# Layer 1's gated convolution product in two column pairs, with stick-breaking scores ahead and heads in pairs

## What was changed

The gate and the value are made for columns 0 and 1 first (both weights, high parts for all, then the tokens' low part, then the weights' low part), then for columns 2 and 3; the convolution starts after the first pair. The unit transposes of the memory keys go behind the first products. The ring of high parts gets a fourth place. The low part of a's second piece goes from VectorE to GpSimd. The transposes for the convolution state move from behind the value product to behind the memory values, and their stores from GpSimd's queue to SyncE's. Scores of heads 0 to 3 and the layernorm's sums go within the value product, those of heads 4 to 7 behind it, in banks that are held. ScalarE and VectorE take heads 4 to 7 together, so that functions of one table stand together, and TensorE's products with v go in pairs. The samples' groups take Abs, Exp, Ln in pairs.

```diff
+            for m in "ga":
+                for q in range(2):
+                    pe.wait_ge(*at("w_hi", m, 1, q))
...
+                    for i in range(2):
+                        if q == 0:
+                            phase_banks[m, i] = open_bank(m, i)
+                        for kk in range(4 * q, 4 * q + 4):
+                            gated_product(m, i, kk, 0, 0)
...
+            for m in "ga":
+                for i in range(2):
+                    for kk in range(KD):
+                        gated_product(m, i, kk, 1, 0)
             for t in range(2):
                 unit_transpose(UNIT["mk", 1, t])
-            for q in range(2):
-                phase(("g", 1), q, xs, channels_of("g"), None, tokens_hi_waits(3, q), tokens_lo_waits(3, q))
...
-            for q in range(2):
-                phase(("a", 1), q, xs, channels_of("a"))
...
+            for m in "ga":
+                for q in range(2):
+                    pe.wait_ge(*lo_ready((m, 1), q))
+                for i in range(2):
+                    for kk in range(KD):
+                        ins = gated_product(m, i, kk, 0, 1)
+                    ins.then_inc(full[phase_banks[m, i]], 1)
...
+                for i in range(2, NCH):
+                    phase_banks[m, i] = open_bank(m, i)
+                    for kk in range(KD):
+                        for xa, wa in ((0, 0), (1, 0), (0, 1)):
+                            ins = gated_product(m, i, kk, xa, wa)
...
-            phase(("v", 1), 0, xs, rows_of("v", 1), range(TILES))
...
             for hd in range(2):
                 stick_scores(hd)
+            phase(("v", 1), 0, xs, rows_of("v", 1), range(TILES))
+            for hd in range(2, 4):
+                stick_scores(hd)
+            layernorm_sums()
             phase(("v", 1), 1, xs, rows_of("v", 1), range(TILES))
...
+            layernorm_squares()
+            for hd in range(4, NH):
+                stick_scores(hd)
             self_attention(1)
...
-                weight_lo(("cv", 1), 0)
-                weight_lo(("cv", 1), 1)
-                weight_lo(("q", 1), 0)
+                weight_lo(("a", 1), 1)
...
                     taps_product(0)
+                    weight_lo(("cv", 1), 0)
+                    weight_lo(("cv", 1), 1)
+                    weight_lo(("q", 1), 0)
...
-                log1p(1)
-                for pair in range(NH // 2):
-                    weights(pair)
...
+                act.wait_ge(*at("conv", "sums"))
+                stick_exps((2, 3))
+                stick_logs((2, 3))
...
+                weights(0)
+                weights(1)
                 new_values(1)
+                stick_exps(range(4, NH))
+                head_out(1, 0)
+                stick_logs(range(4, NH))
...
+                weights(2)
+                for hd in (4, 5):
+                    head_weights(1, hd)
+                weights(3)
...
+            for c in range(2):
+                gated(c)
...
+                    if (c0, j) == SAMPLE_SUMS[0]:
+                        for c in range(2, NCH):
+                            gated(c)
```

More of the change, by code:

```diff
@@ L169, in hold, with keep @@
         self.held.add(b)
+    def keep(self, *key):
+        self.held.add(self.table[key][0])
     def drop(self, *key):
@@ L264, in decoder_step @@
         PT_t = sb("PT", 1024)
-        stick_S = [gain[:, 512 * i:512 * i + 384] for i in range(2)] + [hTbuf[:, 384 * i:384 * i + 384] for i in (2, 3)]
+        stick_S = [gain[:, 512 * i:512 * i + 384] for i in range(2)] + [big[:, 10240 + 384 * i:10624 + 384 * i] for i in range(2)]
         stick_L = [big[:, 14336 + 384 * i:14336 + 384 * i + 384] for i in range(4)]
-        stick_P = [Pr_t[:, 0:384], Pr_t[:, 512:896], hTbuf[:, 1536:1920], hTbuf[:, 1920:2304]]
+        stick_P = [Pr_t[:, 0:384], Pr_t[:, 512:896]] + [big[:, 11008 + 384 * i:11392 + 384 * i] for i in range(2)]
         S = [S_t[:, 0:320], S_t[:, 320:640]]
@@ L435, in taken, with unit_rows @@
             return free[b], use
+        def unit_rows(u):
+            rows = ROWS[UNITS[u][2]]
+            return (osam[0] if UNITS[u] == ("k", 1, 2) else nbuf[u % 2])[0:rows, :]
         def view(ap, offset, dims):
@@ L486, in hi_piece @@
         def hi_piece(key, q):
-            o_ = HI_RING[key[1]][hi_index(key, q) % 3]
+            o_ = HI_RING[key[1]][hi_index(key, q)]
             return big_r[:, o_:o_ + PIECE]
@@ L501, in hi_free, with state_stores @@
         def hi_free(key, q):
-            i = hi_index(key, q) - 3
-            if i < 0:
-                return None
-            old = (HI_SLOTS[key[1]][i // 2], key[1])
-            return at("w_used", *old) if i % 2 == 0 else banks.of(*releases.get(old, ("fl",)))
+            ring, n = HI_RING[key[1]], hi_index(key, q)
+            earlier = [i for i in range(n) if ring[i] == ring[n]]
+            if not earlier:
+                return None
+            old = (HI_SLOTS[key[1]][earlier[-1] // 2], key[1])
+            if earlier[-1] % 2 == 0 and old not in (("g", 1), ("a", 1)):
+                return at("w_used", *old)
+            return banks.of(*releases.get(old, ("fl",)))
         def lo_ready(key, q):
             return at("w_lo" if ("w_lo", *key, q) in marks.known else "w_lo_pool", *key, q)
+        def state_stores(queue, l, name, nbuf_, src):
+            queue.dma_start(o[name + "_s"][0, :, 0:nbuf_ - NS], a[src][0, :, NS:nbuf_]) \
+                .then_inc(*sets(("state_out", "conv_state_out")[l], l, by=16))
+            queue.wait_ge(*taken("pst" if l == 0 else "cst", "p"))
+            queue.dma_start(o[name + "_p"][0, 0], PT[0][P - nbuf_:P, :]).then_inc(*sets(("state_out", "conv_state_out")[l], l, by=16))
+            queue.wait_ge(*taken("pst" if l == 0 else "cst", "s"))
+            for b in range(NB):
+                queue.dma_start(o[name + "_s"][0, b, nbuf_ - NS:nbuf_], PT[1][b * NS:(b + 1) * NS, :]) \
+                    .then_inc(*sets(("state_out", "conv_state_out")[l], l, by=16))
         block = ctx.enter_context(nc.Block())
@@ L661, in stick_scores @@
                 c = hd // 2
[L662 to L667, removed]
+                b = open_bank("s", 1, hd)
+                if hd >= 4:
+                    banks.keep("s", 1, hd)
                 for qt in range(2):
@@ L714, in prompt_scores, with prompt_weights @@
                     ins.then_inc(full[b], 1)
-            def prompt_values(l, hd, between):
+            def prompt_weights(l, hd):
                 probs = Pr[hd % 2] if l == 0 else stick_P[hd % 4]
@@ L725, in prompt_values @@
                 ins.then_inc(full[b], 1)
-                between()
+            def prompt_values(l, hd):
                 pe.wait_ge(*taken("pt", l, hd))
@@ L835, in self_attention @@
                     prompt_scores(l, 1)
-                else:
-                    for hd in range(2):
-                        banks.drop("s", 1, hd)
                 for hd in range(NH):
@@ L841, in self_attention @@
                         prompt_scores(l, hd + 2)
[L842 to L849, removed]
+                    prompt_weights(l, hd)
+                    cache_transpose(stage, 0, hd)
+                    if l == 0:
+                        prompt_values(l, hd)
+                    elif hd % 2:
+                        prompt_values(l, hd - 1)
+                        prompt_values(l, hd)
+                        if hd == 3:
+                            layernorm_spread()
+                        if hd < 4:
+                            for later in (hd + 3, hd + 4):
+                                banks.drop("s", 1, later)
                 for hf in range(2):
@@ L1110, in _, with gated_product @@
                 phase(("ck", 1), q, memT, rows_of("mk", 1), range(2), memory_hi_waits(1, q), memory_lo_waits(1, q))
+            for t in range(2):
+                banks.keep("z", "mk", 1, t)
             for t in range(TILES):
                 tokens_to_channels(3, t)
+            gated_w = {m: [[p_.rearrange("p (k n) -> p k n", k=KD // 2) for p_ in (piece((m, 1), 0), piece((m, 1), 1))]
+                           for piece in (hi_piece, lo_piece)] for m in "ga"}
+            def gated_product(m, i, kk, xa, wa):
+                return mm(bank[phase_banks[m, i]][:, 0:T], gated_w[m][wa][kk // 4][:, kk % 4, i * P:(i + 1) * P], xs[xa][kk],
+                          start=(kk, xa, wa) == (0, 0, 0), stop=(kk, wa) == (KD - 1, 1))
+            for m in "ga":
+                for q in range(2):
+                    pe.wait_ge(*at("w_hi", m, 1, q))
+                    if m == "g":
+                        for w_ in tokens_hi_waits(3, q):
+                            pe.wait_ge(*w_)
+                    for i in range(2):
[4 more added lines that the diff above has]
+            for q in range(2):
+                for w_ in tokens_lo_waits(3, q):
+                    pe.wait_ge(*w_)
+            for m in "ga":
+                for i in range(2):
+                    for kk in range(KD):
```

(190 more changed lines are left out.)

17 lines of the change are left out of this document (5 added, 12 removed).

## What the kernel has to compute

```python
def odd_mixer(h, ...):
    z = h @ w_in                                   # 1024 -> 5 * 512
    a, g, q, k, v = jnp.split(z, ..., axis=-1)     # a: value, g: gate
    y_c, conv_state = conv_module(a, g, ...)       # a * sigmoid(g), causal conv of width 31,
                                                   # layernorm over channels, silu
    y_d = stick_breaking_attention(q, k_all, v_all, ...)   # 8 heads of 64, log1p(exp) and sums along the keys
    return jnp.concatenate([y_c, y_d], axis=-1) @ w_out, (k, v, conv_state)
...
x = x + cross_attention(...)
x = x + moe_swiglu(...)                            # 8 experts, top 2
```

## Where the time went without the edit

| | |
|---|---|
| median of 3 runs | 1884.66 us (1882.15 to 1891.64) |
| profiled execution, its time | 1885.83 us |
| its span | 1884.0 us |
| TensorE busy | 1789.3 us (95%) |
| VectorE busy | 1291.0 us (69%) |
| ScalarE busy | 1083.9 us (58%) |
| GpSimd busy | 173.8 us (9%) |

### Its profile

The page is one execution under the profiler, slowest core; times in us unless marked ns, Lnnn a source line. Parts: engine busy times, 40 slices in busy tenths (PEclk is TensorE's granted clock), DMA queues, the critical chain, the costliest instruction groups (busy, mean ns, idle before and its releaser), DMA issues.

```text
span 1884.0 us, 23805 instructions
## 1 busy us (share of the span) xinstructions
PE 1789.3 (95%) x8733; PEld 1418.8 (75%) x8733; DVE 1291.0 (69%) x1241; ACT 1083.9 (58%) x1070; POOL 173.8 (9%) x169
## 2 busy tenths in 40 slices
PE   7988998999998987999899999999999999999997
PEld 6776454999996965454688888888888888888876
DVE  5533254544436794343689888898888988898797
ACT  5433333332214457532677777777787787777674
POOL 4220010000002850010100000000000000000010
PEclk9989999999998998999899999999999999999999
DMA  9542326644425542427499999999999999999995
GB/s 307 175 157 62 123 79 223 197 138 134 156 95 206 193 152 84 132 86 253 186 390 367 386 389 363 396 373 379 390 364 396 373 380 393 363 394 380 373 377 209
DMA packets 237137, 497.88 MB, mean 264 GB/s; under 512 B 15074, under 2 KB 46962, under 8 KB 237053
## 3 DMA queue, kind: packets, MB, share of 16 engines
q1 hardware_dynamic: 224029, 479.11, 70.8%
q0 software_dynamic: 4544, 13.57, 2.0%
q10 hardware_dynamic: 8496, 4.33, 0.8%
HBM read 480.46 MB, written 17.35 MB: 264 GB/s over the span
## 4 chain that ended last, share of the span: by engine, by line
PE 56%; DVE 3%; DMA 1%; ACT 1%; issue 1%; POOL 0%; SPq 0%; DVEq 0%; ACTq 0%; POOLq 0%
PE bank L1193 46%; PE bank L562 3%; PE bank L1271 1%; DMA small_ring<-in_we_down 1%; PE bank L657 1%; DMA big<-in_we_down 1%; PE bank L803 0%; DVE small_ring_r L3138 0%; DVE big_r L3138 0%; PE bank L747 0%; PE bank L1232 0%; PE bank L1249 0%; PE bank L1219 0%; PE bank L732 0%; PE bank L552 0%
## 5 line engine op out<-in xcount | busy, mean ns | idle before, releaser
L1806 ACT ACTIVATE big_r<-small_ring 128x2048 fp32r<-128x2048 f32 x248 | 471.0, 1915 | 135.9 <-DMA small_ring<-in_we_up 46.0
L3138 DVE TENSOR_TENSOR small_ring_r<-small_ring,big_r 128x2048 fp32r<-128x2048 f32 x192 | 436.7, 2288 | 35.7 <-ACT big_r L1806 34.7
L1193 PE MATMUL bank<-big_r,hT_r 128*128 128x512 f32 x1024 | 384.3, 393 | 1.6 <-DVE kM_r L3144 1.6
L1193 PE MATMUL bank<-small_ring_r,hT_r 128*128 128x512 f32 x768 | 301.2, 392 | 0.0
L1193 PE MATMUL bank<-big_r,kM_r 128*128 128x512 f32 x704 | 274.4, 390 | 0.0
L3138 DVE TENSOR_TENSOR big_r<-big,small_ring_r 128x2048 fp32r<-128x2048 f32 x96 | 219.4, 2291 | 39.9 <-ACT small_ring_r L1806 39.9
L1193 PEld LDWEIGHTS bank<-big_r,hT_r 128*128 128x128 f32 x1024 | 192.4, 188 | 41.0 <-issue 1.8
L1806 ACT ACTIVATE small_ring_r<-big 128x2048 fp32r<-128x2048 f32 x96 | 183.3, 1916 | 50.8 <-DMA big<-in_we_up 28.6
L1193 PEld LDWEIGHTS bank<-small_ring_r,hT_r 128*128 128x128 f32 x768 | 144.3, 188 | 29.9
L1193 PEld LDWEIGHTS bank<-big_r,kM_r 128*128 128x128 f32 x704 | 132.4, 188 | 26.6
L1806 ACT ACTIVATE big_r<-big 128x2048 fp32r<-128x2048 f32 x59 | 113.2, 1919 | 44.2 <-DMA big<-in_we_down 13.5
(11 more groups left out here) (429 smaller groups left out, 3026.8 us busy)
## 6 DMA issues: line engine op xcount, KB each, us to landing
small_ring<-in_we_gate SPq DMA_DIRECT2D x80, 1024.0 KB, 6.0
small_ring<-in_we_up SPq DMA_DIRECT2D x64, 1024.0 KB, 5.6
big<-in_we_down SPq DMA_DIRECT2D x64, 1024.0 KB, 5.7
big<-in_we_up SPq DMA_DIRECT2D x48, 1024.0 KB, 6.7
small_ring<-in_we_down SPq DMA_DIRECT2D x48, 1024.0 KB, 5.8
big<-in_we_gate SPq DMA_DIRECT2D x32, 1024.0 KB, 5.3
small_ring<-in_w_gate SPq DMA_DIRECT2D x11, 1024.0 KB, 5.5
small_ring<-in_w_up SPq DMA_DIRECT2D x11, 1024.0 KB, 7.9
```

The source lines that it names most:

```text
L1193: ins = mm(dst, x_hi_lo[xa][kk], wcols, start=(m < 2 or j == 0) and kk == 0 and (xa, wa) == (0, 0), stop=(m < 2 or j == STAGES - 1) and kk ...
L1806: return A(out, in_, ACT.Copy)
L3138: V.tensor_tensor(low[i % PRING], raw[i % PRING], high[i % PRING].bitcast(F32), ALU.subtract) \
```

## On the chip

Change in run time: -0.67%.

The changed kernel takes 1873.55 us (median of 7, 1870.58 to 1876.21) against 1886.12 us of the kernel before (7 runs): ratio 0.9933, 95% interval 0.9919 to 0.9947. That is 12.6 us (0.67%) faster, where 22 us were forecast; 1873.6 lies in the stated range of 1852 to 1877 us, 10.6 us above the forecast 1863 us. The profiled execution spans 1872.5 us, 11.5 us less than before.

The account below looks back on a forecast made before the run. The prediction took TensorE in layer 1's mixer to be bound by VectorE. Some 16 us from the earlier convolution, about 4 us in the heads and 2 us from the samples' tables made about 22 us: 1863 us, range 1852 to 1877 us.

Parts of the forecast that it names:

- The convolution starts 15 to 18 us sooner and ends near 672 us: Layer 1's mixer, VectorE: first gate and value pair ready near 610 us, convolution ending within the value product.
- The 8.0 us wait for the first masked weights goes: Layer 1's heads: first weights ready about when TensorE leaves v, so its 8.0 us wait disappears.
- A new wait of 5 to 10 us ahead of heads 4 to 7: Layer 1's heads: heads 4 to 7 come in one lump of sums on VectorE, adding a 5 to 10 us wait.
- 16 us from the start plus 4 us from shorter waits and a higher clock: Layer 1's heads: end some 16 us sooner with the convolution, plus about 4 us from shorter waits and higher clock.
- 2 us from the samples' grouped tables: Samples' part: grouping table functions on ScalarE saves 2 us.
- The shift should reach the end: Behind the heads: no transfer holds the gain back and TensorE is busy throughout the experts, so it reaches the end.
- The other side, GpSimd late with the low parts: In q, k and v TensorE stalls for GpSimd's low parts: 1896 us; slower by over 0.5% had chance 0.04.

## Afterwards

### Why the prediction was right in direction and too large by 9 us

**The main cause.** The gain of 12.6 us (1886.1 to 1873.6 us) comes from two parts which need each other. With the column pairs alone the kernel took 1882.95 us (ratio to the kernel before 0.9988); with the reordered heads alone, 1888.83 us (1.0018); with both, 0.9933. The pairs start the convolution on VectorE, 61 us of work almost without a pause, 17.7 us sooner, and it ends at 674.7 instead of 688.9 us. The new order puts the scores of heads 0 and 1 ahead of the value product and those of heads 2 and 3 and the layernorm's sums within it, so that ScalarE and VectorE have logarithms, centring and running sums to do while TensorE is busy with the second part of the value product (8.5 us). TensorE leaves that product at the same time in both kernels (688.6 and 688.8 us); from there to the samples' scores it took 48.4 us before and 32.1 us after. Without the order, VectorE, done early, stood 7.07 us for the logarithms of heads 0 and 1. Without the pairs, TensorE stood 8.4 us within the value product for VectorE. A third part, the samples' groups taken in pairs, works against the two: with it undone and the rest kept, the kernel took 1868.20 us (ratio 0.9898). The kernel with the reordered heads alone carries that loss too. The smaller parts, such as the fourth place in the ring of high parts, were not run alone.

**The convolution starts 15 to 18 us sooner and ends near 672 us: nearly right.** Its inputs started 17.7 us sooner (610.18 instead of 627.86 us), its first tap 18.0 us sooner (612.28 instead of 630.24 us), and it ended at 674.69 us, 14.2 us sooner. Lost from the first tap on: 1.2 us for the inputs of columns 2 and 3, which now stand among the taps; 0.4 us more of waiting for GpSimd's products; and 2.2 us because the last addition took 2.58 instead of 0.42 us, held up by GpSimd (see below).

**The 8.0 us wait for the first masked weights goes: right.** VectorE masks the first weights from 688.61 us on, as TensorE leaves the value product at 688.8 us. TensorE goes straight to the squares' sums and four heads' scores, and has its first weights without a wait.

**A new wait of 5 to 10 us ahead of heads 4 to 7: right.** It is 5.8 us, with 0.9 us ahead of heads 6 and 7. Putting the mask of heads 4 and 5 ahead of the sums of heads 6 and 7 made them 2.6 and 4.1 us, the same sum, so the order does not make the wait. That its length does (11.7 us of sums) is what is left; it was not varied.

**16 us from the start plus 4 us from shorter waits and a higher clock: too much.** The heads ended 16.1 us sooner, not 20. The convolution's end gave 14.2, and the rest of the heads 1.9: the stretch from its end to the samples' scores was 48.1 us (688.87 to 736.99) and is 46.2 us (674.69 to 720.90). In this stretch TensorE's waits fell from 15.9 to 8.8 us and its mean granted clock rose from 0.75 to 0.85, so both effects that the forecast named are there. But part of this is only that the stretch now holds the second part of the value product, which in the kernel before was over by the convolution's end. What is left is 1.9 us of the 4, and 14.2 of the 16. Behind the value product the clock is still mixed, 0.79 on average up to the samples' scores: three transposes took 0.85 us in places and 0.49 us in others, the lower and the upper level (1.2 and 2.4 GHz).

**2 us from the samples' grouped tables: wrong in sign.** This is the step that failed. It counted table loads (1.28 us each; 10 before and 6 after in the samples' part) as if ScalarE alone were the path. In the second half of the samples the path goes through VectorE's sums, and pairing makes them wait for both groups' Ln. TensorE waits 1.6 us more there, and in the first profile its next product, at a lower clock in part, took 8.51 instead of 7.11 us. A second loss comes at the start of the experts: TensorE's mean granted clock there was 0.77 to 0.78 over 40 us in the four profiles with pairs and 0.83 to 0.84 in the four without, and the way from the second half's values to an early product of the experts took 155.1 to 155.9 us against 153.0 to 153.3 us. Why is open. With the pairing undone alone the kernel took 1868.20 us against 1871.89 us beside it on the same chip, so the pairs cost 3.7 us where a gain of 2 us was forecast.

**The shift should reach the end: nearly.** Of the 13.3 us by which the changed kernel leads at the second half's values, 11.4 us are left at that product of the experts and 11.5 us at the end of the profile, so the experts themselves pass it on.

**The sum.** By the profiles: 14.2 (convolution) + 1.9 (heads) - 2.8 (samples) - 1.9 (up to and into the experts) = 11.4 us, the difference of the spans being 11.5 and that of the medians 12.6; the forecast was 16 + 4 + 2 = 22. That the time fell into the range is owed to its width: it reaches down to a gain of about 8 us.

**The other side, GpSimd late with the low parts: did not happen.** TensorE waits 0.5 us for a low part of VectorE's, up to 606.3 us, and from there to 665 us for none, though GpSimd was busy 37.5 of the 50 us from 600 us on.

### What to carry to other kernels

When one engine's long chain is the limit, starting it sooner pays only as far as the other engines' streams let its successor run: here either half of the change moved the time by 0.2% at most, and both together brought it down by 0.7%. Move the start and the consumers' place in the queue together, and test them apart. Before grouping functions by table, look whether ScalarE is the path: here VectorE's sums ran beneath the table loads, the ungrouped kernel was 3.7 us faster, and its four more loads cost nothing.

### What the runs showed of the hardware

VectorE's elementwise subtraction or addition with both inputs in SBUF and GpSimd's elementwise work held each other up, the one that began second waiting. In the changed kernel VectorE made three low parts while GpSimd made one:

```profile
597.25 2.28 DVE L2555 TENSOR_TENSOR small_ring_r<-small_ring,big_r 128x2048 fp32r<-128x2048 f32 x1
599.45 6.73 DVE L2555 TENSOR_TENSOR small_ring_r<-small_ring,big_r 128x2048 fp32r<-128x2048 f32 x1
606.10 2.28 DVE L2555 TENSOR_TENSOR small_ring_r<-small_ring,big_r 128x2048 fp32r<-128x2048 f32 x1
...
598.21 5.82 POOL L1699 TENSOR_TENSOR small_ring_r<-small_ring,big_r 128x2048 fp32r<-128x2048 f32 x1
...
669.79 4.62 POOL L1699 TENSOR_TENSOR small_ring_r<-small_ring,big_r 128x2048 fp32r<-128x2048 f32 x1
```

The first, begun ahead of GpSimd's, took its usual 2.28 us, and GpSimd's took 5.82 us, where four others took 4.6 us each. The second, begun 1.2 us into GpSimd's, took 6.73 us and ended 2.15 us behind it (GpSimd's ends at 604.03 us); the third took 2.28 us again. The low part that was handed to GpSimd thus took 4.4 us from VectorE (6.73 - 2.28), nearly twice the 2.28 us that it would have cost there, though TensorE waited only 0.5 us for it. The convolution's last addition, started at 672.11 us, ended at 674.69 us, 0.3 us behind the end of GpSimd's operation at 674.41 us. The taps, which read their second input from a bank, were not slowed: 30 of them took 11.84 us in both kernels, with GpSimd at work beneath nearly all of them before and beneath about half of them after. The Trainium skill, "SBUF — State Buffer", section "Who interferes with whom", says that a VectorE instruction with two SBUF inputs contends with a GpSimd instruction that reads SBUF, and that one with at most one SBUF input, outside the perf modes that use two ports, does not. These rows agree with it.

The table loads took 1283 ns each in both kernels, and an Exp that ended at 757.34 us was followed by the load for Ln at 757.36 us and by Ln at 758.66 us. The Trainium skill, "ScalarE: Activation LUTs", section "What ACT_TABLE_LOAD costs", gives 1283 ns for the load, which agrees, and 1380 ns for a drain beside it; no gap of that size stands around the loads here, and the measurement decides.
